# Rows of experts 0 and 1 by one-hot products, and other places on VectorE for a convolution, slab low parts and output matrices

### What is the reference?

```python
def rms_norm(x, g):
    y = xf * lax.rsqrt(jnp.mean(xf * xf, axis=-1, keepdims=True) + NORM_EPS)
    return (y * g).astype(x.dtype)

def hybrid_mixer(h, w_in, ...):
    z = h @ w_in                                   # 1024 x 5376 columns
    q, k, v, xr, gr, u, gates = jnp.split(z, cuts, axis=-1)
    o_attn = window_attention(q, k, v, attn_sink)
    xc = centred_dwconv(xr, conv_w, conv_b)        # 4 taps
    h_f = rg_lru_dir(xc, ..., False)
    h_b = rg_lru_dir(xc, ..., True)
    o_lru = jax.nn.gelu(gr) * (h_f + h_b)
    ...                                            # state-space branch on u: o_ssm
    g = jax.nn.sigmoid(gates.reshape(b, l, N_BRANCH, D_MODEL))
    proj = jnp.einsum('blkw,kwd->blkd', branches, w_branch)
    return jnp.sum(proj * g, axis=2) @ w_out

def hier_moe(x, ...):                              # top group, then top 2 of its 4 experts
    ...
    for gi in range(N_GROUPS):
        hg = jax.nn.silu(jnp.einsum('td,edf->tef', xt, w1[gi])) * jnp.einsum('td,edf->tef', xt, w3[gi])
        hg = hg * combine[:, gi, :, None]
        y = y + jnp.einsum('tef,efd->td', hg, w2[gi])

# in reference():
hn = rms_norm(x, norm1_g); x = x + hybrid_mixer(hn, ...)
hn = rms_norm(x, norm2_g); x = x + hier_moe(hn, ...)
return rms_norm(x, final_norm_g)
```

### What was edited?

Six things are done:

1. The squares of `x` are shared between ScalarE (tiles 0 and 2) and VectorE (tiles 1 and 3), and a root of one element goes ahead of them on ScalarE.
2. The convolution of channel tile 0 goes ahead of the power tables on VectorE, and within the scans of tile 0 the low part of a slab goes ahead of the last sum.
3. The output matrices of tile 0 are made direction by direction with a slab's low part between; those of tile 1 go ahead of two gatings; the low part that follows gate slab (0, 2) goes to right behind the lag kernels.
4. The rows of expert 1 are made by one-hot products as well, in two further PSUM banks; the gather of expert 1 and its turning are gone.
5. The first two of four weight chunks of expert 0 are split on VectorE before the scalars of the round count, and rows of expert 0 are released to TensorE two k at a time.
6. The small sums of the group weights go behind the first expert's step.

```diff
-    (0, 2): [("K", 0)], (0, 3): [("M", 0), ("R", 0), ("O", 1)], (0, 4): ...
+    (0, 2): [("K", 0)], (0, 3): [("M", 0), ("R", 0)], (0, 4): ...
@@ gpsimd
             pool.wait_ge(slot_out, 16 * 2 * NT)
-            indices(1, 1, 1)
-            indices(0, 0, 0)
+            for i in range(4):
+                indices(i, i % 2, i)
             pool.wait_ge(xg_zero, 1)
             pool.wait_ge(h2_out, 16 * NT)
-            gather(1, 1, 1)
-            for i in range(2):
-                indices(i + 2, i, i + 2)
@@ tensor
-            chosen_rows(slice(0, NT - 1), 0)
+            chosen_rows(0, slice(0, NT - 1), 0)
             ranks(slice(NT - 1, NT), 1)
-
-            chosen_rows(slice(NT - 1, NT), 1).then_inc(xg_turned, 1)
+            for t in (NT - 2, NT - 1):
+                for h in range(2):
+                    pe.wait_ge(*emptied("big", ("wo", t, h)))
+            chosen_rows(1, slice(0, NT - 1), 0)
+            chosen_rows(0, slice(NT - 1, NT), 1).then_inc(xg_turned, 1)
+            chosen_rows(1, slice(NT - 1, NT), 1).then_inc(xg_turned, 1)
...
-                pe.wait_ge(rows_lo, i + 1)
                 if not first:
+                    pe.wait_ge(rows_lo, i + 1)
                     pe.wait_ge(hh_ready, i)
                 for c in range(KC):
+                    if first:
+                        pe.wait_ge(first_lo, c + 1)
                     pe.wait_ge(w13_lo, i * KC + (c + 1))
...
             hidden(0, 0, True)
-            turn_rows(1, 1, False)
@@ scalar
-            for t in range(NT):
+            fn(sm[:, 81:82], epsb, ACT.Sqrt)
+            for t in range(0, NT, 2):
                 act_e.wait_ge(x_in[t], 16)
                 fn(act[:, t * D:(t + 1) * D], xt[:, t, :], ACT.Square, accum_out=ssq[:, t:t + 1]).then_inc(squares, 1)
@@ vector
+            for t in range(1, NT, 2):
+                dve.wait_ge(x_in[t], 16)
+                nc.vector.tensor_tensor_reduce(out=act[:, t * D:(t + 1) * D], in0=xt[:, t, :], in1=xt[:, t, :], scale=1.0,
+                                               scalar=0.0, op0=MUL, op1=ADD, accum_out=ssq[:, t:t + 1]).then_inc(squares, 1)
...
+            convolve(0)
+
             for lo, n, by in ((1, 1, 1), (1, 2, 2), (1, 4, 4)):
...
                 link(nc.vector.tensor_tensor_scan(l_v[:, 1, ::-1], ...))
+                if ct == 0:
+                    rest_of(("u", 1))
                 link(tt(l_v[:, 0, :], l_v[:, 0, :], l_v[:, 1, :], ADD))
...
             block_diagonal(0)
+            output_matrices_back(0, (0,))
+            rest_of(("g", 0, 0))
             output_matrices_back(0)
             for b in (0, 2):
                 for d in range(KT):
-                    if d and (b == 2 or d % 2):
+                    if d and (b == 2 or d in (5, 7)):
                         rest_of(("g", b, d - 1))
                     if b == 0 and d % 2:
                         rest_of(("g", 0, d))
+                        if d == 3:
+                            output_matrices_back(1)
                         gated(0, d - 1)
                         gated(0, d)
                         rest_of(("p", 0, d // 2))
                     for step, ct in SSM_STEPS.get((b, d), []):
                         if step == "K":
                             lag_kernels(ct)
+                            if (b, d) == (0, 2):
+                                rest_of(("g", 0, 2))
...
+            def first_rows(e):
+                for k in range(KT):
+                    dve.wait_ge(first_hi, 2 * e + k // 4 + 1)
+                    ins = stt(xgTl[:, e, k, :], chosen_banks[e][k // 4][:, (k % 4) * P:(k % 4 + 1) * P], g2c[:, k:k + 1],
+                              xgTh[:, e, k, :].bitcast(f32), MUL, SUB)
+                    if e == 0 and k % KC_K == KC_K - 1:
+                        ins.then_inc(first_lo, 1)
...
+            for c in range(2):
+                w13_parts(0, 0, c)
...
-            for c in range(KC):
+            first_rows(0)
+            for c in range(2, KC):
                 w13_parts(0, 0, c)
+            first_rows(1)
+            step(0, 0, first=True)
```

More of the change, by code:

```diff
@@ L282, in hybrid_block @@
         slot_i = sb("slot_i", [P, 2, NT], i32)
-        rt2 = sb("rt2", [P, 24])
+        rt2 = sb("rt2", [P, 28])
         idx = sb("idx", [P, IW, 2], i32)
@@ L356, in hybrid_block @@
         x1T = late[:, 0:2048].rearrange("p (b k s) -> p b k s", b=4, k=4)
-        chosen = U[:, 0:NT * P].rearrange("p (t s) -> p t s", t=NT)
+        chosen = U[:, 0:2 * NT * P].rearrange("p (e t s) -> p e t s", e=2, t=NT)
         pair = (h2, mix[:, :].rearrange("p (t d) -> p t d", t=NT))
@@ L375, in hybrid_block @@
         _, rstd2, ssq3, rstd3 = [sm[:, 64 + 4 * i:68 + 4 * i] for i in range(4)]
-        g2c, ssq2, half2, first_root = rt2[:, 0:8], rt2[:, 8:16], rt2[:, 16:20], rt2[:, 20:24]
+        g2c, ssq2, half2 = rt2[:, 0:8], rt2[:, 8:16], rt2[:, 16:20]
+        first_root = rt2[:, 20:28].rearrange("p (e t) -> p e t", e=2)
         epsb = sm[:, 80:81]
@@ L381, in hybrid_block @@
         rs = [xc[:, 768 + 4 * i:772 + 4 * i] for i in range(16)]
+        places1 = xc[:, 1120:1124]
         rg = [xc[:, 832 + 16 * i:848 + 16 * i].rearrange("p (t e) -> p t e", t=NT) for i in range(8)]
@@ L387, in hybrid_block @@
                  "sc": [ctx.enter_context(nc.psum_tensor(f"sc{i}", [P, 512], f32)) for i in range(2)]}
+        chosen_banks = (banks["tp"], banks["big"][2:4])
         rings = {"big": BIG, "tp": TP, "sc": SC}
@@ L420, in hybrid_block @@
         xg_zero, wge_ready, chosen_ready, x1_half = sem("xg_zero"), sem("wge_ready"), sem("chosen_ready"), sem("x1_half")
+        first_hi, first_lo = sem("first_hi"), sem("first_lo")
         xg_turned, rows_hi, rows_lo, hid_full, silu_done, hh_ready = sem("xg_turned"), sem("rows_hi"), sem("rows_lo"), sem("hid_full"), sem("silu_done"), sem("hh_ready")
@@ L1125, in ranks, with chosen_rows @@
                 mmul(rb[:, after], cst[:, K_ONE:K_ONE + P], before[:, after], start=True, stop=True).then_inc(full["sc"], 1)
-            def chosen_rows(tiles, part):
-                pe.wait_ge(chosen_ready, part + 1)
+            def chosen_rows(e, tiles, part):
+                pe.wait_ge(chosen_ready, 2 * part + e + 1)
                 for k in range(KT):
                     for t in range(tiles.start, tiles.stop):
-                        ins = mmul(banks["tp"][k // 4][:, (k % 4) * P:(k % 4 + 1) * P], xres[:, t, k * P:(k + 1) * P],
-                                   chosen[:, t, :], start=(t == 0 and k % 4 == 0), stop=(t == NT - 1 and k % 4 == 3))
+                        ins = mmul(chosen_banks[e][k // 4][:, (k % 4) * P:(k % 4 + 1) * P], xres[:, t, k * P:(k + 1) * P],
+                                   chosen[:, e, t, :], start=(t == 0 and k % 4 == 0), stop=(t == NT - 1 and k % 4 == 3))
                 return ins
@@ L1140, in _ @@
             pe.wait_ge(*emptied("tp", ("x1", NT - 1, 1)))
-            chosen_rows(slice(0, NT - 1), 0)
+            chosen_rows(0, slice(0, NT - 1), 0)
             ranks(slice(NT - 1, NT), 1)
-            chosen_rows(slice(NT - 1, NT), 1).then_inc(xg_turned, 1)
+            for t in (NT - 2, NT - 1):
[4 more added lines that the diff above has]
+            chosen_rows(1, slice(NT - 1, NT), 1).then_inc(xg_turned, 1)
             def turn_rows(i, h, first):
-                pe.wait_ge(xg_in[h], (i + h) * 8)
+                pe.wait_ge(xg_in[h], (i - h) * 8)
                 if not first:
@@ L1502, in _ @@
             fn(rs[8], rs[7], ACT.Exp).then_inc(w_exp, 1)
[L1504 to L1509, removed]
+            for e in range(2):
+                act_e.wait_ge(xg_turned, e + 1)
+                for k in range(KT):
+                    ins = fn(xgTh[:, e, k, :], chosen_banks[e][k // 4][:, (k % 4) * P:(k % 4 + 1) * P], ACT.Identity,
+                             scale=g2c[:, k:k + 1])
+                    if k % 4 == 3:
+                        ins.then_inc(first_hi, 1)
             act_e.wait_ge(full["sc"], SC.index(("rank", 1)) + 1)
@@ L1518, in step @@
                     w13_parts(i + 1, (slot + 1) % 4, KC - 1)
-                    rows_in(i + 1, 1 - h, first)
+                    if not first:
+                        rows_in(i + 1, 1 - h, False)
                 if not first:
@@ L1636, in _, with convolve @@
                 link(tt(bbv[:, :, r], bt[0], bt[1], op))
+            def convolve(ct):
+                dve.wait_ge(pad_zero, 2)
+                dve.wait_ge(*emptied("big", ("xr", ct)))
+                w = [prm[:, R_CW + i * CT + ct:R_CW + i * CT + ct + 1] for i in range(CONV)]
+                link(ts(xcv[:, ct, :], xrv[:, ct, 0:T], w[0], prm[:, R_CB + ct:R_CB + ct + 1], MUL, ADD))
+                for i in range(1, CONV - 1):
+                    link(stt(xcv[:, ct, :], xrv[:, ct, i:i + T], w[i], xcv[:, ct, :], MUL, ADD))
+                stt(xcv[:, ct, :], xrv[:, ct, 3:3 + T], w[3], xcv[:, ct, :], MUL, ADD).then_inc(conv_done, 1)
+            convolve(0)
             for lo, n, by in ((1, 1, 1), (1, 2, 2), (1, 4, 4)):
```

(40 more changed lines are left out.)

### Where does the old version spend its time?

One profiled execution on the slowest core, in us unless ns is written; L12 is line 12 of the kernel. 1 busy time (PEld: TensorE's weight loads), 2 busy tenths in 40 slices (PEclk: granted clock), 3 DMA queues, 4 the chain that ended last, 5 costly groups with the idle time before them and its releaser, 6 DMA issues.

```text
span 799.3 us, 10437 instructions
## 1 busy us (share of the span) xinstructions
PE 697.2 (87%) x3586; PEld 508.2 (64%) x3586; DVE 466.8 (58%) x782; ACT 353.6 (44%) x521; POOL 296.1 (37%) x408
## 2 busy tenths in 40 slices
PE   1997899988999997879999999999858999999940
PEld 1874677776676766667788787455556777666620
DVE  2797844785756557655454246221666777766617
ACT  6435668653666541212324531021145666655403
POOL 2391936443777778805500200000142333323000
PEclk9898999999999998979999999999978999999985
DMA  7330231202110222133223595001449999999436
GB/s 228 90 105 27 79 80 27 54 27 80 53 52 27 80 80 78 44 90 83 73 73 92 175 337 205 0 27 53 134 123 341 369 338 312 344 324 352 145 125 257
DMA packets 113825, 111.56 MB, mean 140 GB/s; under 512 B 15707, under 2 KB 101879, under 8 KB 113720
## 3 DMA queue, kind: packets, MB, share of 16 engines
q1 hardware_dynamic: 106944, 100.15, 39.8%
q0 software_dynamic: 6288, 10.31, 3.9%
q10 hardware_dynamic: 552, 0.56, 0.2%
HBM read 104.49 MB, written 12.66 MB: 147 GB/s over the span
## 4 chain that ended last, share of the span: by engine, by line
PE 72%; DVE 12%; ACT 5%; SPq 3%; issue 3%; DMA 3%; ACTq 1%; POOLq 0%; DVEq 0%
PE big L846 13%; PE big L848 12%; PE big L847 12%; PE big L1106 7%; PE big L1187 5%; PE tp L827 4%; PE sc L1164 3%; PE sc L1165 3%; PE sc L1166 3%; PE big L1041 2%; DMA r<-in_moe_w 2%; DVE wl L488 2%; SPq L599 2%; PE big L922 2%; SPq L603 2%
## 5 line engine op out<-in xcount | busy, mean ns | idle before, releaser
L846 PE MATMUL big<-hnh,wh 128*128 128x512 f32 x336 | 136.7, 407 | 3.8 <-DVE wl L488 3.7
L848 PE MATMUL big<-hnh,wl 128*128 128x512 f32 x336 | 133.4, 397 | 0.0
L847 PE MATMUL big<-hnl,wh 128*128 128x512 f32 x336 | 133.0, 396 | 0.0
L488 DVE TENSOR_TENSOR wl<-wraw,wh 128x1024 fp32r<-128x1024 f32 x52 | 70.4, 1361 | 43.9 <-ACT wh L1265 42.8
L1265 ACT ACTIVATE wh<-wraw 128x1024 fp32r<-128x1024 f32 x58 | 60.6, 1052 | 65.7 <-PE big L848 37.5
L846 PEld LDWEIGHTS big<-hnh,wh 128*128 128x128 f32 x336 | 64.5, 192 | 25.4 <-DVE wl L488 6.7
L848 PEld LDWEIGHTS big<-hnh,wl 128*128 128x128 f32 x336 | 64.3, 191 | 14.2
L847 PEld LDWEIGHTS big<-hnl,wh 128*128 128x128 f32 x336 | 64.7, 193 | 12.9
L1187 PE MATMUL big<-r,late 128*128 128x512 f32 x128 | 58.1, 596 | 4.8 <-DMA r<-in_moe_w 3.5
L1164 PE MATMUL sc<-w13h,xgTh 128*128 128x512 f32 x128 | 53.1, 415 | 8.5 <-DVE xgTl L2079 6.0
L1106 PE MATMUL big<-r,mix 128*128 128x512 f32 x128 | 57.8, 597 | 1.8 <-DVE mix L1787 1.5
(11 more groups left out here) (325 smaller groups left out, 1456.5 us busy)
## 6 DMA issues: line engine op xcount, KB each, us to landing
r<-in_moe_w SPq DMA_DIRECT2D x32, 1024.0 KB, 12.8
wraw<-in_w_in SPq DMA_DIRECT2D x38, 512.0 KB, 3.8
h<-in_moe_w SPq DMA_DIRECT2D x8, 1024.0 KB, 12.3
act<-in_moe_w SPq DMA_DIRECT2D x8, 1024.0 KB, 13.0
wraw<-in_w_branch SPq DMA_DIRECT2D x8, 512.0 KB, 3.8
r<-in_w_out SPq DMA_DIRECT2D x8, 512.0 KB, 8.1
r<-in_x SPq DMA_DIRECT2D x4, 512.0 KB, 6.2
wraw<-in_w_in SPq DMA_DIRECT2D x8, 256.0 KB, 3.6
```

The source lines that it names most:

```text
L488: tensor_tensor(wl[:, m % 2, :], wraw[:, m % WR, :], wh[:, m % 2, :].bitcast(f32), SUB).then_inc(lo_done(m)[0], 1)
L846: mmul(bank[:, :], w[0][:, k, :], rhs[0][:, k, :], start=(k == 0), stop=False)
L847: mmul(bank[:, :], w[0][:, k, :], rhs[1][:, k, :], start=False, stop=False)
L848: ins = mmul(bank[:, :], w[1][:, k, :], rhs[0][:, k, :], start=False, stop=(k == ks - 1))
```

### What were the times without the change?

| what | value |
|---|---|
| median of the runs | 799.77 us |
| the profiled execution: time, span of the core | 800.98 us, 799.3 us |
| TensorE matmul busy | 697.2 us (87%) |
| VectorE, ScalarE, GpSimd busy | 466.8 us, 353.6 us, 296.1 us |
| TensorE matmul busy in 40-60, 60-80, 80-100 us | 18.29, 15.41, 17.58 us of 20 |
| TensorE matmul busy in 300-340, 340-380 us | 33.12, 36.00 us of 40, granted clock 0.87 in both |
| TensorE matmul busy in 580-620 us | 28.20 us of 40, granted clock 0.79 |
| issue of the w1 and w3 load of expert 2, and of the gather for expert 1 | 598.20 us, 593.79 us |
| first hidden product of expert 0, its last part, the first of expert 1 | 595.51 us, about 601.8 us, 607.99 us |

### What was predicted before the run?

Outside the experts TensorE was taken to bound the kernel, with gaps where VectorE's order makes it wait. Early 7.5, middle 9 and experts 0.5 sum to 17 us, less 2 us for other waits: 785 us, range 777 to 794 us.

### Faster or slower?

The kernel now needs 1.1% less time.

| | before | after |
|---|---|---|
| median of four runs | 799.86 us | 791.00 us |
| lowest to highest | 796.97 to 800.31 us | 788.55 to 791.52 us |
| profiled execution: time, span | 800.98 us, 799.3 us | 791.52 us, 789.8 us |
| TensorE, VectorE busy | 697.2, 466.8 us | 695.0, 474.3 us |

The ratio after to before is 0.989, with a 95% interval of 0.9861 to 0.9919: 8.9 us faster.

The account below looks back on a forecast made before the run.

Parts of the forecast that it names:

- the early part: Start to the recurrence: first root, earlier convolution of tile 0 and an earlier low part, together about 7.5 us gained.
- the experts: Expert stage: hidden product of expert 1 about 3 us sooner, given back to full DMA engines; net 0 to 1 us gained.
- forecast of 9 us for the stage: Middle: low part between output-matrix directions 5.1 us sooner, tile 1 matrices 2 us, low part behind lag kernels perhaps 2 us.
- 2 us for the matrices of tile 1: Middle, before 355.41 us: output matrices made earlier shorten TensorE's 4.00 us wait; 2 us counted, since the gatings are pushed back.
- Start: First root loses a 1.28 us table load, half the squares leave ScalarE; 1.5 us counted, as first weights must land.
- 4 us because the scans start sooner: Early part: convolution of tile 0 ahead of the power tables; VectorE's work stays, so scans start only some 4 us sooner.
- 2 us because a low part stands one sum earlier: Early part: the low part of 2.29 us at 91.38 us stands one sum earlier, worth about 2 us.
- TensorE's 6.3 us of idle time: Before the recurrence's gates: TensorE idles 6.30 us for the convolution of tile 0; such gaps were said to lie on the path.
- 2.5 us late: Experts: weight load of expert 2 waits for the first gather into buffer 1, now expert 3's, issued about 2.5 us later.
- The deduction of 2 us: Whole sum: 2 us taken off the 17 us of gains, for gains that meet another wait.
- the strongest way to a slower kernel: Tile 1 matrices stall gate buffers 5 us, twice; GpSimd's splits take early gain; weight stream costs 3 us: about 804 us.

### Why was the prediction right in its direction and too large in its size?

The forecast was 785 us with a range of 777 to 794 us, and the measured median is 791.00 us against 799.86 us before. The direction was right, and the time lies within the range. The gain is 8.9 us where 15 us were forecast; two terms of the sum, for the early part and for the experts, were wrong.

**The main cause of the gain** is VectorE's order in the middle of the mixer. TensorE had nothing to do until one weight slab's low part was there, and that subtraction stood behind the second direction of the output matrices. Moved between the directions, it comes a direction sooner, and the lead over the kernel before grows by 7.1 us at that place (3.7 to 10.9 us). With only this low part put back the kernel took 794.44 us, so 3.4 of the 8.9 us hang on it at the end. With the other two moves of this stage put back instead (the output matrices of tile 1 behind the gatings, and the low part behind gate slab (0, 2) in its old place) the kernel took 792.72 us, 1.7 us more, a cost that is only just clear of the noise. A kernel with all three moves put back was not run, so their joint worth is read from the traces alone: the stage gains 7.9 us in the trace of the kernel after, and 10.6 to 10.7 us in the traces of four kernels that have this stage unchanged and differ elsewhere. The forecast of 9 us for the stage lies between, and its mechanism was right.

Its 2 us for the matrices of tile 1, made on VectorE and on GpSimd, met a new wait: TensorE waited 4.0 us for VectorE's half before, and after it waited for GpSimd's half, 8.8 us in the trace of the kernel after and 2.7 us in each of those four, followed there by 3.8 us for a copy on VectorE. The 8.8 us are no steady cost of the change. With the two moves put back TensorE waited 9.6 us, for VectorE's half again.

**Start.** Forecast 1.5 us, for a table load of 1.28 us and half of the squares off ScalarE. The first high part of a slab is 2.0 us sooner (2.1 to 2.3 us in the traces of the six further kernels). Right.

**Early part: the step that failed.** The forecast counted 1.5 us of the start, then 4 us because the scans start sooner, then 2 us because a low part stands one sum earlier: 7.5 us in all. The traces show 2.4 us, and 2.0 of them are the start. Three things were wrong:

- The start was counted twice. The scans start 4.8 us sooner (76.19 instead of 80.99 us), but the 2.0 us of the start are within that. What the earlier convolution gave is 2.8 us and not 4. The start and the convolution together could give no more than VectorE's idle time of 5.13 us ahead of the scans, because VectorE's own work ahead of them stayed where it was in time: the last instruction of it starts at 74.54 us, before at 74.64 us.
- A sooner start was taken for a sooner end. The scans of tile 0 up to their output took 10.5 us before and 13.5 us after. Of the 3.0 us, 1.9 us are the low part put among them. In both kernels most of these instructions run beside GpSimd's input matrices, and 1.2 us of VectorE take 2.0 us; now the first does so too (2.12 instead of 1.23 us).
- The low part was taken to be what TensorE waits for. Behind it stood another condition only about 1.5 us away: the output of the scans (91.46 us before) lets ScalarE start the sigmoids that free PSUM banks. The low part, put ahead of that output, delays it. The output came 1.8 us sooner, at 89.68 us, which is less than the 2.0 us of the start.

The runs bear this out. With both early moves put back the kernel took 791.07 us, the same as with them (791.00), though a wait of TensorE of 6.6 us and one of VectorE of 4.8 us returned: the moves win 2.7 us at the start of the scans and lose 3.0 us within them. So TensorE's 6.3 us of idle time was on the path to the scans, but its removal reached their start by less than half and their output not at all.

What bounds this stretch after the change is VectorE, and GpSimd beside it. With GpSimd's input matrices held back until those scans are done, the kernel took 782.85 us, 8.2 us less: seven instructions of VectorE took 7.4 us instead of 13.5 us. That is not what took the forecast's gain back, since the kernel before paid most of it too; it is time that the forecast did not see. The Trainium skill says of the two engines ("SBUF — State Buffer", section "SBUF: two separate sides"): their shared port pair is "an exclusive lock, not a bandwidth split", and it binds VectorE operations with two SBUF inputs against GpSimd operations that read SBUF. The traces agree: the tensor-tensor operations and the scans lengthen from 1.2 to 2.0 us, one for one in turn with GpSimd's, which take 1.9 to 2.1 us there and 1.1 us where none of VectorE's runs beside them.

**Clock.** 1.6 us came near 190 us, where the granted clock was 1.00 after and 0.91 before with about the same work (16.85 and 17.64 of 20 us busy). No term foresaw it; in the traces of the six further kernels the lead does not grow there, so it is no steady gain of the change. It is luck of this one trace, as the 8.8 us of waiting in the middle are its bad luck.

**Experts: the other step that failed.** The forecast said 0 to 1 us gained; the stage lost 2.4 us (1.9 to 4.5 us over the five kernels with this form of it). Its form was right. The first hidden product of expert 1, whose rows no longer wait for a gather, starts 3.5 us sooner within the stage (592.57 instead of 607.99 us, with 11.9 us of lead when the stage began) where about 3 us were forecast. That lead is given back by expert 3, because the DMA engines are full and the end follows the start of the weight stream.

What was mis-sized is that start. The load of expert 2 waits for the first gather into buffer 1, which used to be the first gather of all and is now the second, behind four index loads. It was taken to be 2.5 us late and is 5.9 us late within the stage. The further gather and index loads, which the forecast had in mind, cost 2.2 us. The scatter ahead of them takes 2.6 us longer, which no term held, and it starts 1.5 us later within the stage, which other traces with the same stage show only in part. Two gathers fewer in the full stretch (3.1 us) don't cover the sum. With the wait taken away the kernel took 783.95 us, 7.1 us less: the load then starts 12.6 us sooner and the last expert 9.2 us sooner. With the wait moved to the gather just ahead it took 793.35 us, no gain: the load starts only 1.3 us sooner and the other gather falls into the full stretch. The one-hot rows of expert 1, the order of the first weight chunks and the place of the small sums were not put back by themselves, so their shares are read from the traces.

**The deduction of 2 us** for gains that meet another wait was the right thought and too small: the early part alone fell 5.1 us short. The forecast also named the strongest way to a slower kernel, 804 us: ScalarE's gate buffers stall, the early gain goes to GpSimd's splits, and the weight stream starts later. Two of its parts came true in small: about 0.9 us of the early gain went to GpSimd, by its input matrices and not its low parts, and the weight stream starts later. A stall of ScalarE's gate buffers shows in no wait of TensorE.

By the two traces the sum reads so: the early part fell 5.1 us short, the middle 1.1 us and the experts 2.9 us (2.4 us lost where 0.5 us were to be gained), 9.1 us in all. The deduction of 2 us and the luck of 1.6 us near 190 us cover part of it, and some 5.5 us remain, the way from 785 to 791 us.

### What carries over to other kernels?

- An idle gap of the busiest engine is worth only what the engine that ends it gains. Before pricing a gap, ask whether that other engine (here VectorE, busy for all but 1.1 of the 20 us from 40 to 60 us before the change) has less work afterwards; if it only works in another order, the gap moves. Follow the gap to the next place where the engines meet: there VectorE had waited 5.13 us, and all that was gained ahead of it together could be no more, since VectorE's own work ended no earlier. And look for the second condition behind the one that a move removes: here it was about 1.5 us away.
- Where VectorE carries the path, look at what GpSimd does meanwhile. A single wait that holds GpSimd's work out of a serial stretch of VectorE gave 8.2 us here, nearly as much as the whole change.
- If a stage is bound by DMA, its end is when the stream starts plus its bytes. Look at what the first load of the stream waits for each time that something ahead of it is reordered.
- Compare a stage in more than one trace before a wait in it is called a cost of the change. The wait of 8.8 us for GpSimd's matrices stood in one trace; four other kernels with the same stage had 2.7 us.

### What did the runs show of the hardware?

- A VectorE operation with two inputs in SBUF waits in these traces until a running GpSimd operation ends. In the kernel with GpSimd held back, one low part of GpSimd still meets the convolution (VectorE and GpSimd, timeline):

```profile
68.67 2.50 POOL L492 TENSOR_TENSOR wl<-wraw,wh 128x1024 fp32r<-128x1024 f32 x1 [8.12 <-ACT wh L1274]
68.95 2.77 DVE L1661 SCALAR_TENSOR_TENSOR xc<-xrp,prm,xc 128x512 f32<-128x512 f32 x1
```

  VectorE's operation, 0.75 us where GpSimd is idle, is issued behind GpSimd's and ends at 71.72 us, 0.55 us behind GpSimd's end at 71.17 us.
- A scatter that GpSimd issues can take longer beside VectorE. The last scatter into the slot table took 0.96 us before. After, two low parts of VectorE run beside it and it took 3.59 us:

```profile
576.96 2.35 DVE L2056 TENSOR_TENSOR w13l<-r,w13h 128x1024 fp32r<-128x1024 f32 x2
```

  It began at 576.55 us and ended at 580.14 us, 0.8 us behind them. The two low parts stand there because the change moved them ahead of the round count; no run put them back alone, so that they are the cause is argued from the trace. The Trainium skill warns of such a delay in the same section of "SBUF — State Buffer", for VectorE operations in a two-port mode: GpSimd "cannot write the descriptors" meanwhile. Here the longer scatter shows beside VectorE operations with two inputs of 32-bit floats.
- A wait of TensorE can cost more than its length. After the idle 10.4 us that end at 90.54 us, the first products stand 0.43 us apart and then 0.23 us. The first twelve take 5.4 us and the next twelve 2.8 us, so 2.6 us come on top of the wait; the granted clock in 80 to 100 us is 0.74.
